# One core: the first expert block taken from the first four token tiles, and later first-layer weights loaded in halves

## The chip, the cores and the metric

The kernel runs on one core of one Trainium2 chip. The metric is the device time of one execution, in microseconds (us). Before the change three runs took 556.01, 558.09 and 558.4 us; their median is 558.09 us. TensorE (PE in the rows, its weight loads PEld) does the matrix products, VectorE (DVE), ScalarE (ACT) and GpSimd (POOL) the rest, and SyncE (SP) issues most of the transfers. Indirect gathers and scatters are issued by GpSimd.

## What is computed

The reference is one step of a hybrid network on 640 tokens (512 noisy tokens of a sample, then 128 of a prompt), 1024 wide, in f32. A mixer (a gated linear recurrence beside gated linear attention) ends in a projection and a residual sum. Then comes a mixture of experts: four groups of four experts, of which every token uses two from one group.

```python
x = x + gate1 * mix
h = rmsnorm(x, norm2_g) * (1.0 + scale2) + shift2
gsel = argmax(h @ router_gw + router_gb)                 # group
topv, topi = top_k(softmax(le[gsel]), 2)                 # two experts of the group
act = silu(h @ w13[e][:, :256]) * (h @ w13[e][:, 256:]) * gate[e]
x = x + gate2 * sum over the two experts of act @ w2[e]
```

A final norm follows. The first weights of an expert are 2 MB (1024 x 512), the second 1 MB (256 x 1024).

## The kernel before

Tokens are worked on in five tiles of 128 rows; the last one holds the prompt. All engines run programs written out by hand, and semaphores order them; an engine takes its instructions in program order, so one that waits holds up all behind it.

**The mixer's end.** For each tile `t` TensorE computes the output projection in two halves of eight steps each (`mix`, L1556), and between the steps it does the routing of the tile before: it transposes the new rows (`turn_rows`, L1516), multiplies them with the router's weights (`router`, `logits`), and, once VectorE has made the choice (`choose`, L2134 on), counts for each token which place it has among those of its expert (`rank`, L1540 and L1542: a triangular product and one with the running sum `csum`). VectorE turns the rank into a selection matrix (`put`, ending at L2181), and `table` (L1548) sums from it, for each expert and place, the number of the token that sits there. After the last tile TensorE has only short routing products left, and `keep_on` (L1613) issues nine fillers whose results nobody reads, three and six.

**Blocks.** The chosen rows are handled in 13 blocks of up to 128 rows. A block belongs to one expert with 96 places; in three of the four waves of experts the last 32 rows are a piece of a shared expert of that wave, so that expert is spread over three blocks. The first wave is chosen after tile 0 (`first_wave`), so its weights are loaded while the mixer still runs. When all five tables are summed, VectorE writes the slots of block 0 to 2 (`slot_tok`, L2286 and L2238, semaphore `routed`), GpSimd gathers the rows of block 0 to 2 (L789) from where SyncE has written them, and TensorE transposes them (`turn_x`, L1637). VectorE and ScalarE each copy one half for block 0 (L2292, L1171).

**A block on TensorE.** `hidden(u)` (L1660, or L1664 in four strips of 32 rows with two weight sets) is the first layer, eight steps; `output(u)` (L1694, L1698) is the second. The loop interleaves them: half of `hidden(u + 1)`, the transposes of block u's activations (L1678), the transposes of block u + 2's rows, the other half, `output(u)`. `gates_by_place` (L1626, 20 small matmuls) brings the gate values to the slots; it stands before the loop. VectorE multiplies by the gate in `activate` (L2392) and adds the result to the residual rows in `add_rows` (L2421, L2425); `gather_residual` (L801) and `put_back` (L807) carry these rows.

**Weights.** Four buffers hold first weights, five hold second weights. SyncE issues the loads in one fixed order: a load waits until the block that used its buffer is done (`hid` for the first weights, `y_done` for the second).

## Time and profile before

| | |
|---|---|
| median of three runs | 558.09 us |
| the execution that was profiled | 556.66 us |
| its span, first to last instruction | 554.9 us |
| TensorE busy | 516.5 us, 93% |
| VectorE busy | 289.5 us, 52% |
| ScalarE busy | 195.0 us, 35% |
| mean granted TensorE clock | 0.985 |

Times of rows count from the span's start. Busy time of TensorE holds modelled ends of matmuls, so neighbouring rows overlap a little; the chain of waits has them without overlap. The granted clock is a share of 2.4 GHz. A transfer's landing is counted from its issue on the engine to its semaphore.

### The profile page before, as it was taken

To read this page: it belongs to the slowest core of one execution; us is meant where nothing else is said; L and a number is where in the kernel's file an instruction comes from. 1 tells how busy PE (TensorE), PEld (TensorE's weight loads), DVE (VectorE), ACT (ScalarE), POOL (GpSimd) and SP (SyncE) were. 2 spreads that over 40 slices of the span, in tenths; PEclk is the share of its full clock that TensorE was granted. 3 is DMA by queue.
4 is the path that set the end of the run, shared out by engine and by line. 5 is a ranking of instruction groups with operands and counts; after the bars stand their busy time and mean duration, and the time that the engine had idled before them with its cause. 6 is when DMAs were issued, how large, how long until landed. Compare 5 with 4: busy or idle time off the path is not lost.

```text
span 554.9 us, 7742 instructions
## 1 busy us (share of the span) xinstructions
PE 516.5 (93%) x2960; PEld 258.8 (47%) x2960; DVE 289.5 (52%) x641; ACT 195.0 (35%) x363; POOL 86.5 (16%) x100
## 2 busy tenths in 40 slices
PE   4999799999999999999999999978999999999980
PEld 3654445554443656556654455443534454333320
DVE  4440853958620394411135645567656666666661
ACT  6422369994331221153342112221000153334450
POOL 4000000000340202000000000004022255452413
PEclk9999999999999999999999999998999999999995
DMA  8996737103770870360002594369989999999611
GB/s 314 379 307 204 229 111 268 39 0 105 275 276 27 237 276 0 91 199 1 0 1 85 182 361 169 146 252 344 363 312 386 417 408 413 398 378 403 205 58 69
DMA packets 63400, 120.52 MB, mean 217 GB/s; under 512 B 11698, under 2 KB 31491, under 8 KB 61699
## 3 DMA queue, kind: packets, MB, share of 16 engines
q1 hardware_dynamic: 55160, 104.23, 52.8%
q0 software_dynamic: 8064, 15.75, 7.8%
q8 instruction: 24, 0.39, 0.3%
q14 instruction: 14, 0.11, 0.1%
q10 hardware_dynamic: 138, 0.04, 0.0%
HBM read 112.36 MB, written 21.27 MB: 241 GB/s over the span
## 4 chain that ended last, share of the span: by engine, by line
PE 57%; DVE 4%; DMA 2%; ACT 1%; issue 1%; SPq 0%; POOL 0%; POOLq 0%; ACTq 0%; DVEq 0%
PE ps L1559 12%; PE ms L1664 11%; PE ps L1236 11%; PE ps L1698 5%; PE ms L1660 5%; PE ps L1694 3%; PE ps L1637 2%; DMA mixT<-h_rows,slot_tok 1%; PE ps L1678 1%; DMA sg<-in_state_gla_dram 1%; PE ps L1492 1%; PE ps L1482 1%; PE ps L1436 1%; PE ps L1516 1%; PE ps L1457 1%
## 5 line engine op out<-in xcount | busy, mean ns | idle before, releaser
L1236 PE MATMUL ps<-r,wring 128*128 128x512 f32 (+1 forms) x512 | 143.8, 437 | 1.4 <-ACT mixT L1014 0.9
L1236 PEld LDWEIGHTS ps<-r,wring 128*128 128x128 f32 x512 | 79.1, 191 | 67.3 <-issue 66.3
L1559 PE MATMUL ps<-wring,mixT 128*128 128x512 f32 x160 | 73.3, 601 | 0.5 <-DVE mixT L2075 0.5
L1664 PE MATMUL ms<-wring,tmp 128*32 128x512 f32 x288 | 65.0, 595 | 0.0
L789 POOL DMA_INDIRECT mixT<-h_rows,slot_tok x13 | 17.1, 1319 | 177.6 <-DVE slot_tok L2238 168.5
L1559 PEld LDWEIGHTS ps<-wring,mixT 128*128 128x128 f32 x160 | 28.9, 190 | 30.2 <-issue 30.2
L1336 PE MATMUL ps<-wring,r 128*128 128x512 f32 x80 | 35.6, 598 | 0.5 <-issue 0.5
L1168 ACT ACTIVATE tmp<-ms 128x256 f32<-128x256 f32 x13 | 5.0, 383 | 76.5 <-PE ms L1664 47.8
L1179 ACT ACTIVATE tmp<-xres 128x512 f32<-128x512 f32 x20 | 12.6, 630 | 33.2 <-DVE xres L2425 33.2
L1336 PEld LDWEIGHTS ps<-wring,r 128*128 128x128 f32 x80 | 14.8, 190 | 19.9 <-issue 19.8
L2421 DVE TENSOR_TENSOR tmp<-ps,tmp 128x512 f32<-128x512 f32 x24 | 16.6, 691 | 13.5 <-PE ps L1698 8.8
L1664 PE MATMUL ms<-r,tmp 128*32 128x512 f32 x144 | 21.6, 594 | 0.4 <-DVE tmp L2292 0.4
L1664 PE MATMUL ms<-tmp 128*32 128x512 f32 x144 | 21.7, 594 | 0.0
L1664 PEld LDWEIGHTS ms<-wring,tmp 128*32 128x32 f32 x288 | 15.7, 110 | 12.5 <-issue 12.1
L1236 PE MATMUL ps<-tmp 128*128 128x512 f32 (+1 forms) x64 | 18.2, 438 | 3.5 <-issue 2.9
L2075 DVE TENSOR_TENSOR mixT<-mixT,gd 128x640 f32<-128x640 f32 x4 | 3.3, 826 | 34.5 <-ACT gd L1107 34.5
L1139 ACT ACTIVATE gd<-xres 128x512 f32<-128x512 f32 x10 | 6.3, 630 | 38.4 <-DVE xres L2115 38.4
L1698 PE MATMUL ps<-mixT,gd 128*32 128x512 f32 x72 | 18.1, 594 | 0.0
L1698 PE MATMUL ps<-wring,gd 128*32 128x512 f32 x96 | 18.1, 592 | 0.0
L807 POOL DMA_INDIRECT residual_rows<-xres,back_row x10 | 9.9, 988 | 51.4 <-DVE xres L2425 51.1
L2425 DVE TENSOR_TENSOR xres<-xres,tmp 128x512 f32<-128x512 f32 x24 | 16.6, 692 | 0.8
L2399 DVE COPY gd<-ps 128x256 f32<-128x256 f32 x13 | 5.5, 425 | 22.0 <-PE ps L1678 20.6
(397 smaller groups left out, 851.2 us busy)
## 6 DMA issues: line engine op xcount, KB each, us to landing
wring<-in_ada_w_dram SPq DMA_DIRECT2D x11, 2048.0 KB, 10.5
wring<-in_exp_w_dram SPq DMA_DIRECT2D x7, 2048.0 KB, 10.8
wring<-in_w_in_dram SPq DMA_DIRECT2D x18, 512.0 KB, 5.3
r<-in_exp_w_dram SPq DMA_DIRECT2D x4, 2048.0 KB, 12.9
wring<-in_exp_w_dram SPq DMA_DIRECT2D x8, 1024.0 KB, 6.8
tmp<-in_exp_w_dram SPq DMA_DIRECT2D x4, 2048.0 KB, 14.1
wring<-in_w_out_dram SPq DMA_DIRECT2D x2, 2048.0 KB, 11.8
vtok<-in_exp_w_dram SPq DMA_DIRECT2D x4, 1024.0 KB, 9.7
```

The lines of the kernel that those rows point to most:

```text
L789: pool.indirect_dma_start(gx[:, b, :], None, h2_d[:, :], rows_at(slot_tok[:, e:e + 1]), bounds_check=N - 1, oob_is_err=False).then_inc(gx_ ...
L1179: A(sq[:, cols], xr[:, u % 3, cols], ACT.Square, accum_out=un[:, h, u:u + 1]).then_inc(z_sum, 1)
L1236: i = mm(d, lhsT, r, start=first, stop=last)
L1336: i = mm(dst[:, 0:512], hT[:, k, t * P:(t + 1) * P], w[:, k, :], start=(k == 0), stop=(k == KD - 1))
L1559: i = mm(product(f"mx{t}")[:, half * 512:(half + 1) * 512], mixT[:, k, t * P:(t + 1) * P], w[:, k, :], start=(k == 0), stop=(k == KD - 1))
L1637: i = nc.tensor.transpose(ps[:, 0, k * P:(k + 1) * P], step_of(gx[:, u % 3, :], k), ident[:, :])
L1660: i = mm(ms[:, b, :], xgT[:, b, k, :], e13[load_slot[own]][:, k, :], start=(k == 0), stop=(k == KD - 1))
L1664: i = mm(ms[r:r + 32, b, :], xgT[:, b, k, r:r + 32], w[:, k, :], start=(k == 0), stop=(k == KD - 1), skip_group_check=True)
L1694: i = mm(ps[:, 2, cols], aT[:, b, k, :], e2_steps[load2_slot[own]][k][:, cols], start=(k == 0), stop=(k == DC - 1))
L1698: i = mm(ps[r:r + 32, 2, cols], aT[:, b, k, r:r + 32], w[:, cols], start=(k == 0), stop=(k == DC - 1), skip_group_check=True)
L2421: tt_(g, ps[:, 2, cols], g, ALU.mult).then_inc(y_taken, 1)
L2425: tt_(xr[:, u % 3, cols], xr[:, u % 3, cols], g, ALU.add).then_inc(z_half, 1)
```

## The change

Block 0 no longer takes 96 places of one expert and 32 of another. It takes the first 64 places of the expert of group 0 and the first 64 of the expert of group 3 of the first wave, and only rows of the first four tiles may sit there: if one of the two has fewer than 64 from these tiles, `fill_up` adds what lacks to the running sum, so tokens of the last tile start at place 64. The places 64 to 95 of the two experts go to the last 32 rows of blocks 1 and 2. Their weights are therefore needed in block 0 and in block 1 or 2.

The rank of tile 3, a count and the table of tile 3 move into the second half of the last tile's projection; VectorE writes block 0's slots there (`early_block`), and GpSimd gathers them at once. Rank, count and table of the last tile move between the steps of block 0's first layer, three fillers follow it, and the first six and last three of before are gone. ScalarE copies both halves of the transposed rows of blocks 0 and 1. The gate matmuls move behind block 1's first layer, and the multiplication by the gate moves from the activations to the result of the second layer (`add_rows`), so the gates are needed later. SyncE loads first weights from the fifth on in two halves, each as soon as the half of the layer that used it is done, with the second weights in another order. GpSimd's residual gather of block 3 waits for block 1's rows to be put back. Some semaphores of the start are merged into one count; that part, the new bounds of `place_rank`, and the second layer's weight choice by strips are left out below.

```diff
@@ -166,16 +166,23 @@
         load_slot = [0, 1, 2, 3, 0, 2, 1, 3, 0, 2, 1, 3, 0, 1, 2, 3]
-        freed_by = [None] * 4 + [0, 1, 2, 2, 3, 4, 5, 6, 7, 8, 9, 9]
+        freed_by = [None] * 4 + [1, 1, 2, 2, 3, 4, 5, 6, 7, 8, 9, 9]
         load2_slot = [0, 1, 2, 3, 4, 0, 2, 1, 3, 4, 0, 2, 1, 3, 0, 4]
-        freed2_by = [None] * 5 + [0, 1, 2, 2, 3, 4, 5, 6, 7, 8, 9]
+        freed2_by = [None] * 5 + [1, 1, 2, 2, 3, 4, 5, 6, 7, 8, 9]
...
+        EARLY = 64
+        early_rows = slice(0, EARLY)
         def block_loads(u):
-            own, wave = block_cols[u], block_cols[u] // NG
-            return load_cols.index(own), load_cols.index(shared_col[wave]) if wave in shared_col else None
+            own, wave = load_cols.index(block_cols[u]), block_cols[u] // NG
+            if wave == 0:
+                a, d = load_cols.index(0), load_cols.index(shared_col[0])
+                return [a, a, d, d] if u == 0 else [own] * 3 + [a if u == 1 else d]
+            return [own] * 3 + [load_cols.index(shared_col[wave]) if wave in shared_col else own]
...
@@ -371,6 +378,11 @@
+        def logits_at(t):
+            return ms[:, 0, t * (NG + NE):(t + 1) * (NG + NE)] if t < NT - 1 else ps[:, 1, 640:640 + NG + NE]
...
@@ -659,6 +669,14 @@
+            def load13_halves(n, e):
+                w = first_weights(e)
+                for half in range(2):
+                    sp.wait_ge(hid, 2 * freed_by[n] + half + 1)
+                    steps = slice(2 * half, 2 * half + 2)
+                    sp.dma_start(pairs(e13[load_slot[n]])[:, steps, :], w[:, steps, :]).then_inc(e13_in[load_slot[n]], 16)
...
@@ -693,15 +711,23 @@
             sp.wait_ge(ordered, 2)
-            for n in range(4, NE):
+            def load2_freed(n, e):
+                sp.wait_ge(y_done, 2 * (freed2_by[n] + 1))
+                load2(n, e)
+            later = [expert_of(n) for n in range(4, 8)]
+            load2(4, later[0])
+            for n in range(4, 8):
+                load13_halves(n, later[n - 4])
+            load2_freed(5, later[1])
+            load2_freed(6, later[2])
+            for n in range(8, NE):
                 e = expert_of(n)
-                if n == 4:
-                    load2(n, e)
-                sp.wait_ge(hid, freed_by[n] + 1)
-                load13(n, e)
-                if n > 4:
-                    sp.wait_ge(y_done, 2 * (freed2_by[n] + 1))
-                    load2(n, e)
+                load13_halves(n, e)
+                if n == 8:
+                    load2_freed(7, later[3])
+                load2_freed(n, e)
...
@@ -781,6 +807,11 @@
+            def gather_early():
+                pool.indirect_dma_start(gx[:, 0, :], None, h2_d[0:NS, :], rows_at(slot_tok[:, 0:1]),
+                                        bounds_check=NS - 1, oob_is_err=False).then_inc(gx_in[0], 16)
...
@@ -794,7 +825,7 @@
                     pool.wait_ge(back_out[u % 3], 16 * (u // 3))
-                if u in (10, 11):
+                if u in (3, 10, 11):
...
@@ -821,10 +852,13 @@
+            pool.wait_ge(early_routed, 1)
+            for i in range(2):
+                pool.wait_ge(h2_out[i], 16 * ST // 2)
+            gather_early()
...
                 pool.wait_ge(h2_out[i], 16 * ((NT - i + 1) // 2))
-            gather(0)
...
@@ -1156,20 +1190,27 @@
+            def take_x(u):
+                for half, turned, taken in ((0, first_turned, first_taken), (1, x_turned, x_taken)):
+                    act.wait_ge(turned, u + 1)
+                    A(xgT[:, u, 4 * half:4 * half + 4, :].rearrange("p k n -> p (k n)"), ps[:, 0, 512 * half:512 * half + 512],
+                      ACT.Copy).then_inc(taken, 1)
+            take_x(0)
...
             def silu_of(u):
-                act.wait_ge(hid, u + 1)
+                act.wait_ge(hid, 2 * u + 2)
...
-            act.wait_ge(x_turned, 1)
-            A(xgT[:, 0, KD // 2:, :].rearrange("p k n -> p (k n)"), ps[:, 0, 512:D], ACT.Copy).then_inc(x_taken, 1)
             silu_of(0)
+            take_x(1)
...
@@ -1588,37 +1629,37 @@
                     logits(t - 1)
-                    mix(t, 1, range(1, 6))
+                    if t == NT - 1:
+                        mix(t, 1, range(1, 4))
+                        pe.wait_ge(summed, 2)
+                        mm(ms[:, 1, 400:400 + NE], ones[:, :], csum[:, NT - 2, :], start=True, stop=True, skip_group_check=True)
+                        rank(t - 1)
+                        mix(t, 1, range(4, 6))
+                    else:
+                        mix(t, 1, range(1, 6))
...
                     mm(ms[:, 1, 384:384 + NE], ones[:, :], csum[:, 0, :], start=True, stop=True, skip_group_check=True)
-                if t:
+                if 0 < t < NT - 1:
...
                     turn_rows(t, 0)
+                    table(t - 1)
...
             router(NT - 1, 0)
-            table(NT - 2)
...
-            def keep_on(n):
+            def keep_going_on(n):
...
-            keep_on(3)
-            rank(NT - 1)
-            pe.wait_ge(summed, 2)
-            mm(ps[:, 1, 512:512 + NE], ones[:, :], csum[:, NT - 1, :], start=True, stop=True, skip_group_check=True).then_inc(counted, 1)
-            table(NT - 1)
-            keep_on(6)
...
@@ -1635,35 +1676,34 @@
                     i = nc.tensor.transpose(ps[:, 0, k * P:(k + 1) * P], step_of(gx[:, u % 3, :], k), ident[:, :])
-                    if u == 0 and k == KD // 2 - 1:
+                    if u < 2 and k == KD // 2 - 1:
...
                 b = u % 2
-                if u == 0:
-                    pe.wait_ge(first_taken, 1)
+                if u < 2:
+                    pe.wait_ge(first_taken, u + 1)
...
                     pe.wait_ge(x_taken, u + 1)
-                own, shared = block_loads(u)
-                pe.wait_ge(e13_in[load_slot[own]], 16 * (own // 4 + 1))
-                if own == 2:
-                    pe.wait_ge(e13_head, 16)
-                if shared is not None:
-                    pe.wait_ge(e13_in[load_slot[shared]], 16 * (shared // 4 + 1))
+                loads = block_loads(u)
+                for n in sorted(set(loads)):
+                    pe.wait_ge(e13_in[load_slot[n]], 16 + 32 * (n // 4))
+                    if n == 2:
+                        pe.wait_ge(e13_head, 16)
...
                 for k in ks:
-                    if u == 0 and k == KD // 2:
-                        pe.wait_ge(x_taken, 1)
-                    if shared is None:
-                        i = mm(ms[:, b, :], xgT[:, b, k, :], e13[load_slot[own]][:, k, :], start=(k == 0), stop=(k == KD - 1))
+                    if u < 2 and k == KD // 2:
+                        pe.wait_ge(x_taken, u + 1)
+                    if len(set(loads)) == 1:
+                        i = mm(ms[:, b, :], xgT[:, b, k, :], e13[load_slot[loads[0]]][:, k, :], start=(k == 0), stop=(k == KD - 1))
...
                     for r in range(0, P, 32):
-                        w = e13[load_slot[own if r < CAP else shared]]
+                        w = e13[load_slot[loads[r // 32]]]
...
                                skip_group_check=True)
-                if k == KD - 1:
+                if k in (KD // 2 - 1, KD - 1):
...
@@ -1681,28 +1721,34 @@
             turn_x(0)
-            hidden(0, range(KD))
+            hidden(0, range(0, 2))
+            rank(NT - 1)
+            pe.wait_ge(summed, 3)
+            mm(ps[:, 1, 512:512 + NE], ones[:, :], csum[:, NT - 1, :], start=True, stop=True, skip_group_check=True).then_inc(counted, 1)
+            hidden(0, range(2, 4))
+            table(NT - 1)
+            hidden(0, range(4, KD))
+            keep_going_on(3)
             turn_x(1)
-            gates_by_place()
...
@@ -1712,6 +1758,8 @@
                     hidden(u + 1, range(KD // 2, KD))
+                if u == 0:
+                    gates_by_place()
...
@@ -2164,12 +2212,17 @@
                     V.tensor_copy(csum[:, 0, :], r16[:, 2, 0, :]).then_inc(summed, 1)
-                elif t == NT - 1:
+                elif t >= NT - 2:
...
             rank, over, base, beyond, pos, unit = (rt2[:, n, :] for n in range(6))
+            lack = load_key
+            def early_ends(row):
+                return by_group(row)[:, ::NG - 1, :]
...
@@ -2178,8 +2231,17 @@
                 link(V.tensor_reduce(mine, oh_scr[:, :, t, :], AX.X, ALU.add))
+                if t == NT - 2:
+                    link(ts_(early_ends(lack), early_ends(ms[:, 1, 400:400 + NE]), -1.0 / P, EARLY / P, ALU.mult, ALU.add))
...
+            def fill_up():
+                dve.wait_ge(summed, 2)
+                link(stt(early_ends(lack), early_ends(lack), 0.0, early_ends(in_wave[:, 0, :]), ALU.max, ALU.mult))
+                link(tt_(early_ends(csum[:, NT - 2, :]), early_ends(csum[:, NT - 2, :]), early_ends(lack), ALU.add))
...
@@ -2234,12 +2296,27 @@
                 src = shared_col[wave]
+                if wave == 0:
+                    chain(V.tensor_copy(dst_rows(slice(CAP, P), 1), src_rows(slice(EARLY, CAP), 0)))
+                    return V.tensor_copy(dst_rows(slice(CAP, P), 2), src_rows(slice(EARLY, CAP), src))
...
+            def early_block():
+                gather_table(NT - 2)
+                by_wave(tok_rows[:, 0:NG], tok_sum, slice(0, 1), wave_scr[:, 0:1, :])
+                chain(ts_(slot_tok[early_rows, 0:1], tok_rows[early_rows, 0:1], float(N), None, ALU.add))
+                ts_(slot_tok[EARLY:P, 0:1], tok_rows[early_rows, NG - 1:NG], float(N), None, ALU.add).then_inc(early_routed, 1)
+            def late_gate_row():
+                dve.wait_ge(rows_in[1], 16 * 4)
+                link(tt_(rows[1][3], rows[1][3], rows[0][3], ALU.subtract))
...
@@ -2270,10 +2347,14 @@
                     first_wave()
+                if t == NT - 1:
+                    fill_up()
+                    early_block()
...
                 normed_rows(t)
-            gather_table(NT - 2)
+                if t == NT - 2:
+                    late_gate_row()
...
@@ -2283,18 +2364,23 @@
             by_wave(tok_rows[:, 0:NG], tok_table, slice(0, 1), wave_scr[:, 0:1, :])
-            chain(V.tensor_copy(slot_tok[0:CAP, 0:NG], tok_rows[0:CAP, 0:NG]))
+            chain(V.tensor_copy(slot_tok[0:CAP, 1:NG], tok_rows[0:CAP, 1:NG]))
...
             later_waves()
-            link(tt_(rows[1][3], rows[1][3], rows[0][3], ALU.subtract))
-            dve.wait_ge(first_turned, 1)
-            V.tensor_copy(xgT[:, 0, 0:KD // 2, :].rearrange("p k n -> p (k n)"), ps[:, 0, 0:512]).then_inc(first_taken, 1)
...
+            def activate(u):
+                b = u % 2
+                dve.wait_ge(silu, u + 1)
+                if u >= 2:
+                    dve.wait_ge(a_turned, u - 1)
+                tt_(act_sb[:, b, :], sact[:, b, :], ms[:, b, DE:2 * DE], ALU.mult).then_inc(act_ready, 1)
+            activate(0)
...
@@ -2418,7 +2498,8 @@
                     dve.wait_ge(y_done, 2 * u + h + 1)
-                    tt_(g, ps[:, 2, cols], g, ALU.mult).then_inc(y_taken, 1)
+                    e = block_cols[u]
+                    stt(g, ps[:, 2, cols], slot_gate[:, e:e + 1], g, ALU.mult, ALU.mult).then_inc(y_taken, 1)
...
@@ -2433,17 +2514,20 @@
-            activate(0)
-            decode(slice(0, NE), link)
-            dve.sem_inc(decoded, 1)
...
                 take_a(u)
-                row_gates(u)
+                if u:
+                    row_gates(u)
...
                 activate(u + 1)
+                if u == 0:
+                    gates_of_places()
+                    decode(slice(0, NE), link)
+                    dve.sem_inc(decoded, 1)
+                    row_gates(u)
```

## Rows read from the trace of the kernel before

**Rows 1.** The page's first line.

```profile
span 554.9 us, 7742 instructions
```

**Rows 2.** Busy time by stretch: stretch, length, each engine's busy time, granted clock, DMA share, GB/s.

```profile
420.00:440.00 20.00, 20.00 (x85) 9.33 (x84) 12.09 (x26) 0.77 (x2) 7.07 (x6) 1.00 1.01 406
```

**Rows 3.** TensorE's waits, 383 to 536 us: total, times, longest.

```profile
PE ms L1664 <- DVE tmp L2292: 0.4, 1, 0.4
```

**Rows 4.** The chain of waits at the hand-over: start, length, what.

```profile
358.41 4.38 PE ps L1559 x10
362.79 0.13 PE ms L1540 x2
362.92 0.22 PE ms L1542 x2
363.14 0.48 PE ps L1516 x4
363.63 1.73 PE ps L1559 x4
...
377.01 5.15 DMA mixT<-h_rows,slot_tok
...
382.20 0.76 PE ps L1637 x4
...
383.06 0.70 DVE tmp L2292
...
383.80 7.08 PE ms L1664 x64
...
392.03 2.15 PE ps L1626 x20
394.19 3.57 PE ms L1664 x32
...
402.78 3.43 PE ps L1698 x32
```

**Rows 5.** VectorE's timeline: start, length, engine, line, operation, idle time before.

```profile
361.67 0.17 DVE L2170 TENSOR_TENSOR tmp<-tmp 128x16 f32<-128x16 f32 x1
...
363.62 0.42 DVE L2181 TENSOR_TENSOR tmp<-place_rank,tmp 128x256 f32<-128x256 f32 x1
...
372.32 0.17 DVE L2160 TENSOR_TENSOR tmp<-tmp 128x16 f32<-128x16 f32 x1
...
374.78 0.17 DVE L2284 SCALAR_TENSOR_TENSOR tmp<-ms,tmp 128x16 f32<-128x16 f32 x1 [0.54 <-PE ms L1548]
...
375.60 0.50 DVE L2238 CAST slot_tok<-tmp 32x1 int32<-32x1 f32 x3
...
394.23 0.22 DVE L2255 TENSOR_TENSOR tmp<-ps,tmp 128x64 f32<-128x64 f32 x1 [0.93 <-PE ps L1626]
...
399.31 1.28 DVE L2413 SCALAR_TENSOR_TENSOR tmp<-qk,tmp 128x1024 f32<-128x1024 f32 x1
...
404.57 0.69 DVE L2421 TENSOR_TENSOR tmp<-ps,tmp 128x512 f32<-128x512 f32 x1 [0.82 <-PE ps L1698]
...
408.60 0.19 DVE L2369 TENSOR_TENSOR cnt<-cnt 128x16 f32<-128x16 f32 x1
```

**Rows 6.** ScalarE's timeline: its copy of half of block 0's rows.

```profile
383.47 0.60 ACT L1171 ACTIVATE tmp<-ps 128x512 f32<-128x512 f32 x1 [8.96 <-PE ps L1637]
```

**Rows 7.** Stretches of 0.5 us: length, TensorE busy, granted clock, DMA share, GB/s.

```profile
366.50:367.00 0.50, 0.14 (x1) 1.00 0.00 0
...
375.00:375.50 0.50, 0.50 (x2) 0.50 1.04 344
...
378.50:379.00 0.50, 0.50 (x3) 1.00 0.82 336
```

**Rows 8.** Landings of the row gathers (L789), then of the residual gathers (L801).

```profile
DMA to landing us min/median/max: 4.6/8.1/10.9
DMA to landing us min/median/max: 4.2/8.3/9.1
```

74 lines of the change are left out of this document (33 added, 41 removed).

## The prediction

> **What bounds the kernel now.** I read five views in this order. First the page: the span is 554.9 us [rows 1], and the execution that was profiled took 556.66 us, 1.8 us of it around the span. Then the busy time by stretches: once the expert blocks run, TensorE is busy for all 20.00 us of 420 to 440, VectorE for 12.09 us, and the DMA share is 1.01 at 406 GB/s [rows 2]. The waits of that stage say the same from the other side: between 383 and 536 us TensorE waited for 0.4 us, and that was the first block's copy [rows 3]. So the block stage is TensorE's own work, one block after another, and no weight load, gather or VectorE step ends last in it. What can be gained is the time at which this stage begins. Next, the chain of waits through the place where the mixer's last token tile hands over [rows 4]: TensorE ends the last projection at 363.63 + 1.73 = 365.36 and starts the first expert block's first layer at 383.80. In these 18.4 us the chain runs through VectorE's routing, then 5.15 us of the gather of block 0's rows, 0.76 us of transposes and 0.70 us of copy. Last, the timelines of VectorE and ScalarE and the granted clock give the prices of the steps [rows 5 to 7].
>
> **The change part by part.** All sums are made against the profiled execution.
>
> *The last mixer tile gets longer.* Into the second half of its projection go one count matmul, the rank of tile 3 two steps earlier, and the table of tile 3. The tile's logits are out at 358.41; a step costs 4.38 / 5 = 0.876 us [rows 4], so three steps end at 361.04. There the count must wait for the running sum of tile 3, which VectorE writes at 361.67 + 0.17 = 361.84 [rows 5]: a new wait of 0.80 us. Behind it on TensorE's queue stand all the rest of the tile, and so VectorE's residual of the last half tile. Count 0.22 us (two matmuls of the shape of L1542), rank 0.13 + 0.22 = 0.35 (moved, not added), two steps 1.75, transposes 0.48, table 0.35 (four small matmuls, as the rank's), two steps 1.73. The projection ends at 366.7 instead of 365.36: 0.80 + 0.22 + 0.35 = 1.37 us later. This moves the routing of the last tile by as much; its choice comes at 372.32 + 0.17 + 1.37 = 373.9.
>
> *Block 0 becomes ready early.* VectorE's placing of tile 3 takes 0.90 us from the rank's end (363.14 to 363.62 + 0.42), plus one new small operation of about 0.2: 363.5, before the table's place on TensorE at 364.6. The table's sum, the two group operations and two casts are five of the seven operations that today run from 374.78 to 376.10; I take 0.95 us from 365.3, so the early slots stand at 366.25. That is before the residual at 366.7, so it delays nothing there. GpSimd then needs 0.91 us (376.10 to 377.01 today): gather from 367.15. Its landing is bounded by 4.2 us (the shortest of the residual gathers) and 5.15 us (today's first gather) [rows 4, 8]. A 1 MB half of a weight load is issued in the middle of it, so I take 4.7: 371.85. Then 0.76 for four transposes, 0.60 for ScalarE's copy [rows 6] in place of VectorE's 0.70, and 0.14 of hand-overs: the first layer starts at 373.35, 10.45 us earlier than now.
>
> *But the next block is not ready as early.* This is where most of the 10.45 us goes. The rank and the table of the last tile now stand between the steps of block 0 (64 matmuls in 7.08 us, so 0.885 a step). Two steps to 375.12 (choice at 373.9: no wait), rank and count 0.57 to 375.69, two steps to 377.46 (placing done at 376.4: no wait), table result at VectorE at 378.12. Six operations of 0.19 us each (1.32 / 7) give slots at 379.26, and 0.91 later the gather of block 1 starts at 380.17. With 5.15 us it lands at 385.3. Block 0's first layer is over at 381.35 already, the three fillers run in the wait, and TensorE stands until the gather lands. With 0.76, 0.60 and hand-overs again, block 1's first layer starts at 386.85, against 394.19: 7.34 us earlier. The gate matmuls, 2.15 us at 392.03, used to stand before this point and now stand before block 0's second layer, so they come back. That layer starts at 386.85 + (402.78 - 394.19) + 2.15 = 397.59, against 402.78: **5.19 us** earlier. From there on the order on TensorE is that of before.
>
> *What could be late after that.* VectorE makes the gates after the gate matmuls. That work runs from 394.23 to 400.59 today and holds some 0.9 us that now goes elsewhere, so about 5.4; then come the rows of block 0 and the unit counts (404.57 to 408.79, some 4.0 without its waits) [rows 5]. An estimate from these rows: 397.6 + 9.4 + 0.4 for block 1's copy = 407.4. TensorE asks for it at 409.4. The cover is 2 us; if it were gone each further microsecond would cost one. The residual gather of block 3 now also waits until block 1's rows have been put back, which holds GpSimd's queue, with the later gathers behind it, for about the 8 us that such a transfer takes [rows 8]. A block takes some 12 us of TensorE (8.59 + 3.43 [rows 4]) and the gather is issued more than a block before its rows are added, so I count nothing; without that cover it would cost some 8 less what VectorE can wait.
>
> *Weight loads in halves, weights of block 0 kept for block 1, new order of the second weights.* No wait of TensorE on a load exists [rows 3], so the halves remove nothing that can be seen. They let the first megabyte go one half layer (3.57 us) earlier. The slot that is kept longer holds up one load: its halves may go at 390.4 and 395.4 (half and end of block 1's first layer), where today it may go when block 0's is over, at 390.9. It is needed two blocks later. I price this at nothing; with the DMA share at 1.01 the cost if the cover failed is the landing time past the need. The gate product moved from one VectorE instruction to another (the 0.69 us of L2421 [rows 5]) and the subtraction of the gate rows is done a tile earlier, where VectorE waits for the next half tile; the merged semaphores of the start change no count of instructions that matters: zero for all three.
>
> *The clock.* Today nine fillers stand in the hand-over. Even so, after a stretch in which TensorE had mostly waited for the routing, its granted clock fell to 0.50, the 1.2 GHz level, near 374.9; it was back at 1.00 by 378.5, while the fillers ran [rows 7]. The fillers alone paid for that. In the changed kernel nothing fills 366.7 to 373.35 but four short groups, and what runs next is the first layer. A fall as long as the one in the rows, about 3.5 us, would take at most 1.7 us from a fully busy engine, and nothing if it falls in the wait. I take 1.0, because part of it covers waiting. This delays the table of the last tile and all behind it. The Trainium skill, in TensorE: Matmul & The Clock Gate, Part 1, says the same against the change: throttled is the default, and only activity releases it. The trace agrees, with the 0.50.
>
> The sum: 5.19 - 1.0 = **4.2 us**, 552.5 us against the profiled 556.66. The median of the runs shown is 558.09, 1.4 above the profiled run, and nothing here says why; I put half of that on: **553.2 us**.
>
> The Trainium skill, in DMA: Bandwidth & Descriptors, Anatomy of one DMA, gives a landing of 2.0 us plus size over 436 GB/s. For the 0.5 MB of a gather that is 3.2 us as an estimate, and the sum by it would be about 3.2 us more gain. The 5.15 us in the rows decides against it.
>
> **Rivals.**
> - *No clock loss, short gathers.* Both gathers at 4.2 us give 0.5 and 0.95 more, and no fall gives 1.0 more: gain 6.6, 550.8 us. For it: the DMA share is 0.00 just before the early gather starts [rows 7]. Against it: the median landing is above 8 us [rows 8], and six of the nine fillers have gone.
> - *The clock falls twice,* a second time in the wait for block 1's rows: gain 4.2 - 1.7 = 2.5, 554.9 us. For it: that wait is some 3.5 us with only eight transposes in it. Against it: the three fillers right before.
> - *Given back later:* VectorE's two microseconds of cover, or the residual gather of block 3, does not hold. Two to four microseconds come back: about 556.5 us. For it: VectorE now has gate work, row work and counting in one go. Against it: 8 of 20 us are idle on VectorE in a normal stretch [rows 2].
> - *Slower: block 1's gather lands behind the weights.* The load of block 2's first weights, 2 MB, waits for block 0's gather and so leaves several us earlier, and it may be in flight when block 1's gather starts. The longest gather in the trace took 10.9 us [rows 8]. That is 5.75 more than taken, and with TensorE idle so long the second clock fall comes with it: 553.2 + 5.75 + 1.7 = 560.7 us. The point where it decides is a landing of 9.4 us. Against it: today's first gather took 5.15 with a DMA share of 0.8 to 1 around it [rows 4, 7]; the long ones come with other gathers queued ahead.
> - *It does what it says but for nothing:* block 0 early, block 1 no earlier. That would need slots for block 1 at today's 376.10 plus the whole 7.08 us of block 0; the table stands after half of it. I give this nothing of its own.
>
> **How the numbers follow.** Forecast 0.60; no loss 0.13; two falls 0.14; given back 0.08; slower 0.05. About 0.5% is what a measurement can tell from no change: 2.8 us, so "faster" means below 555.3 us. Faster: 0.60 less 0.02 for its edge, 0.13, and half of two falls: 0.78. Same: 0.17. Slower: 0.05. The range for 8 in 10 is 550 to 557 us: below, the no-loss case with a little to spare; above, the given-back case. The forecast's own range is 551 to 555.
>
> **What would show it.** Right: the first layer of block 0 begins about 10 us earlier against the mixer's end, TensorE then waits for the gather of block 1 (about 2 us before its transposes), block 0's second layer begins 4 to 5 us earlier, and from there to the end the two traces run in parallel. A granted clock of 0.50 over part of block 0's first layer would confirm the fourth term. Wrong: a TensorE wait on a weight load or on VectorE's copy of block 1, a gather of block 1 that takes over 9 us, or a last mixer tile longer by much more than 1.4 us.

## The result, and the profile after

The changed kernel takes 565.95 us (median of four runs, 562.38 to 567.55), the kernel before 557.05 us in the same rounds. The ratio is 1.0151, with an interval of 1.0092 to 1.021. The change was forecast to gain 4.2 us; it loses 8.9 by the medians. The profiled execution took 565.1 us, against 556.66 before, 8.4 us more; the sums below are made against these two.

Four views place the loss. The first is the page's first line, 8.1 us longer than [rows 1]:

```profile
span 563.0 us, 7770 instructions
```

Next, the busy time by stretches of the changed kernel (columns as in [rows 2]). The normal stretch is as before: TensorE is busy for all 20 us, at the same transfer rate. The other rows are the hand-over, where the clock answers to [rows 7]:

```profile
420.00:440.00 20.00, 20.00 (x86) 9.38 (x85) 12.17 (x25) 0.77 (x2) 6.32 (x6) 1.00 1.02 402
366.50:369.90 3.40, 1.69 (x14) 0.57 (x12) 2.08 (x3) 1.23 (x4) 1.24 (x1) 1.00 0.23 29
369.90:375.00 5.10, 1.72 (x12) 1.15 (x13) 3.85 (x18) 0.54 (x3) 0.00 (x0) 0.50 1.00 402
375.00:378.50 3.50, 3.50 (x20) 1.73 (x22) 0.00 (x0) 2.48 (x3) 0.00 (x0) 0.50 0.96 344
378.50:380.20 1.70, 1.70 (x10) 0.17 (x2) 0.00 (x0) 0.00 (x0) 0.00 (x0) 0.53 1.06 395
380.20:384.00 3.80, 3.80 (x34) 1.83 (x38) 1.53 (x9) 1.60 (x3) 0.00 (x0) 1.00 1.00 385
```

Before, the granted clock stood at 0.50 for about 3.5 us. Now it stands there for some 10 us, from 369.9 to 380.2. TensorE had been busy for 1.69 of the 3.40 us before it fell.

The chain of waits through the hand-over (start, length, what) answers to [rows 4]:

```profile
361.92 0.40 PE ms L1635 x2
...
365.37 1.83 PE ps L1600 x4
...
367.35 7.16 DMA mixT<-h_rows,slot_tok
...
374.55 1.98 PE ps L1678 x8
376.53 3.57 PE ms L1704 x16
...
380.90 1.85 PE ms L1704 x16
382.75 0.56 PE ms L1589 x4
...
385.16 4.68 DMA mixT<-h_rows,slot_tok
...
391.31 3.64 PE ms L1704 x32
...
399.92 2.35 PE ps L1667 x20
402.27 3.12 PE ps L1738 x25
```

Block 0 does start earlier, at 376.53 against 383.80. But its second layer starts at 402.27 against 402.78: 0.5 us remains of the forecast gain. So nothing is lost at the front. The loss is a hundred microseconds later, and TensorE's waits from 383 to 546 us show it in one line (total, times, longest; [rows 3] had 0.4 us in all):

```profile
PE ms L1704 <- DMA wring<-in_exp_w_dram: 6.5, 1, 6.5
PE ps L1678 <- DMA mixT<-h_rows,slot_tok: 0.9, 1, 0.9
PE ps L1738 <- DVE gd L2479: 0.5, 1, 0.5
PE ms L1704 <- ACT tmp L1197: 0.2, 1, 0.2
```

The chain of waits puts it at the first half of block 10's first layer (32 of its 64 matmul records): a 1 MB half of its first weights is issued at 485.08 and lands 21.29 us later.

```profile
485.08 21.29 DMA wring<-in_exp_w_dram
506.37 0.25 issue
506.62 5.21 PE ms L1704 x32
511.82 0.43 PE ps L1718 x2
```

In the chain of the kernel before, the same half layer starts 6.1 us sooner and takes 3.43:

```profile
500.52 3.43 PE ms L1664 x32
503.95 0.44 PE ps L1678 x2
```

The busy time by stretches has the granted clock at 0.53 behind the wait:

```profile
506.60:510.00 3.40, 3.38 (x20) 0.98 (x24) 0.00 (x0) 0.00 (x0) 0.00 (x0) 0.53 1.03 415
```

So this half layer ends 7.9 us later than before (511.82 against 503.95). With some 0.2 us behind it and 0.3 us around the span, that is the 8.4.

The loads of the block stage have become slow. The issues of weight loads into that buffer between 380 and 510 us (count, size, median us to landing) were these before:

```profile
wring<-in_exp_w_dram SPq DMA_DIRECT2D x6, 2048.0 KB, 10.4
wring<-in_exp_w_dram SPq DMA_DIRECT2D x4, 1024.0 KB, 9.8
```

and are these after:

```profile
wring<-in_exp_w_dram SPq DMA_DIRECT2D x16, 1024.0 KB, 18.0
```

The same 1 MB takes almost twice as long, with the same bytes moved per second (402 to 415 GB/s against 406). The median alone does not explain the wait, since halves that are issued sooner also wait longer behind other loads: in a run below without a wait for weights (a_oldplaces) the same sixteen loads still need 15.2 us. More is seen when one load's landing is taken apart. A load raises its semaphore 16 times, and the profile counts 16 transfer engines; each report is read here as one engine's share. The trace does not say which engine a report comes from. For the second weights that are issued near 476 us these are the times of the reports (us from the span's start, sorted):

```
before    484.0 484.3 484.4 484.7 484.8 484.9 485.0 486.1 | 487.0 487.2 487.4 487.7 488.2 488.6 488.8 489.5
after     481.3 481.3 481.3 481.4 481.4 481.7 481.7 482.4 | 495.2 495.4 495.8 496.0 496.0 496.1 496.4 497.3
```

Eight shares are in sooner than before, the other eight come 13 us behind them. A number that sums this up is the pause between the eighth and the ninth of 16 reports. Over the loads issued from 380 to 510 us whose reports are all in the trace, its largest value is 2.1 us before and 12.8 after. In the changed kernel it grows from block to block: for second weights, which have a semaphore to themselves (the halves of first weights share one, so their reports mix), issued at 418, 430, 453, 464 and 477 us, it is 2.6, 5.1, 9.0, 11.3 and 12.8 us, some 2 us more with each block of 12 us.

### The profile page after: what moved, and what is told of

Read it like the earlier page. It is cut to its first block, busy times and chain, and to the rows that moved or that the text cites. A ratio compares the mean times of both kernels' runs of the same rounds, so it can differ in the third digit from the quotient of the medians.

```text
span 563.0 us, 7770 instructions
## 1 busy us (share of the span) xinstructions
PE 516.3 (92%) x2950; PEld 256.7 (46%) x2950; DVE 288.8 (51%) x645; ACT 196.6 (35%) x366; POOL 86.4 (15%) x101
## 4 chain that ended last, share of the span: by engine, by line
PE 53%; DMA 7%; DVE 3%; ACT 1%; issue 1%; SPq 0%; POOL 0%; POOLq 0%; DVEq 0%; ACTq 0%
PE ps L1600 11%; PE ps L1277 11%; PE ms L1704 10%; PE ms L1700 5%; PE ps L1738 4%; DMA wring<-in_exp_w_dram 4%; PE ps L1733 2%; PE ps L1678 2%; DMA mixT<-h_rows,slot_tok 2%; DMA sg<-in_state_gla_dram 1%; PE ps L1718 1%; PE ps L1533 1%; PE ps L1523 1%; PE ps L1477 1%; PE ps L1557 1%
## 5 line engine op out<-in xcount | busy, mean ns | idle before, releaser
L1704 PE MATMUL ms<-wring,tmp 128*32 128x512 f32 x288 | 68.7, 614 | 0.2 <-ACT tmp L1197 0.2
L1704 PE MATMUL ms<-r,tmp 128*32 128x512 f32 x144 | 32.5, 657 | 6.5 <-DMA wring<-in_exp_w_dram 6.5
L812 POOL DMA_INDIRECT mixT<-h_rows,slot_tok x1 | 1.2, 1243 | 156.0 <-DVE slot_tok L2313 156.0
L2502 DVE SCALAR_TENSOR_TENSOR tmp<-ps,tmp 128x512 f32<-128x512 f32 x24 | 18.0, 750 | 12.5 <-PE ps L1738 7.8
L1277 PE MATMUL ps<-tmp 128*128 128x512 f32 (+1 forms) x64 | 19.9, 469 | 3.5 <-issue 2.9
L1678 PE MATMUL ps<-ident,mixT 128*128 128x128 f32 x104 | 15.6, 295 | 3.7 <-DMA mixT<-h_rows,slot_tok 3.7
L832 POOL DMA_INDIRECT xres<-residual_rows,slot_tok x13 | 14.4, 1108 | 23.2 <-issue 14.9
```

Of the source, the lines that this page charges most:

```text
L832: pool.indirect_dma_start(xr[:, u % 3, :], None, xacc_d[:, :], rows_at(slot_tok[:, e:e + 1]), bounds_check=N - 1, oob_is_err=False).then_i ...
L1277: i = mm(d, lhsT, r, start=first, stop=last)
L1678: i = nc.tensor.transpose(ps[:, 0, k * P:(k + 1) * P], step_of(gx[:, u % 3, :], k), ident[:, :])
L1704: i = mm(ms[r:r + 32, b, :], xgT[:, b, k, r:r + 32], w[:, k, :], start=(k == 0), stop=(k == KD - 1), skip_group_check=True)
L2502: stt(g, ps[:, 2, cols], slot_gate[:, e:e + 1], g, ALU.mult, ALU.mult).then_inc(y_taken, 1)
```

## Experiments

Two theories were open. *Places* (P in the expectations): the diff also changes the bounds with which `place_rank` deals an expert's rows out to the 128 places, from (0, 96) and (96, 128) to (0, 64), (64, 96) and (96, 128). An expert has 80 rows on average (640 tokens with two experts each, 16 experts). Before, these were spread over places 0 to 95; now 64 of them stand densely in places 0 to 63, and places 64 to 95 are half empty. By these bounds places 0 to 63 hold 56 of an expert's 80 rows before and 64 after. If a half of the places belongs to a half of the transfer engines, the row transfers load one half more, and its share of each weight load comes late. *Loads* (L): the rival is that the halves and their new order did it.

**The numbering alone, in the kernel before** (b_split).

```diff
-            for lo, hi in ((0, CAP), (CAP, P)):
+            for lo, hi in ((0, 64), (64, CAP), (CAP, P)):
```

> The kernel before with one line of the change: the places of an expert are numbered in three ranges (0 to 63, 64 to 95, 96 to 127) instead of two (0 to 95, 96 to 127). Theory P (places): the first 64 tokens of every expert now sit in partitions 0 to 63 and the empty places in 64 to 95, so the row gathers and scatters load half of the transfer engines more than the other half; weight loads finish late on that half. Then this kernel, otherwise the old one, waits for the weights of block 10 too: +4 to +9 us (561 to 566 us), second part of a load landing 15 to 22 us after issue, against 16.4 at most before. Theory L (the loads in halves and their new order cause the wait): no change, 555.5 to 558.5 us, longest landing as before.

Measured: 562.56 us, ratio 1.0119 (1.0077 to 1.0161). The kernel before, with one line changed and no other part of the change, now waits for weights:

```profile
PE ms L1664 <- DMA wring<-in_exp_w_dram: 4.0, 1, 4.0
```

and the place is block 10 again, half clock included:

```profile
484.31 18.79 DMA wring<-in_exp_w_dram
...
503.34 5.21 PE ms L1664 x32
```

With loads of unchanged size and order, 1 MB lands after 14.0 us in place of 9.8 (median of the same four loads). The largest pause between the halves is 9.2 us; it grows from 0.5 us for the load at 417 us to 9.0 for the one at 464. The numbering alone is enough to make a loss of this kind, here 5.3 us.

**The change without the numbering** (a_oldplaces). Block 0 leaves out part of its two experts' rows here, since these no longer all stand in the places that it copies; its time is not that of a whole result.

```diff
-            for lo, hi in ((0, EARLY), (EARLY, CAP), (CAP, P)):
+            for lo, hi in ((0, CAP), (CAP, P)):
```

> The changed kernel with the two old ranges of places. Block 0 then leaves out some of its rows (its early slots hold places whose tokens are not known yet), the work per block stays. Theory P: the wait of about 6.5 us on the weights before block 10 is gone and with it the clock fall behind it (1.6 us): 556 to 559 us. Theory L: the wait stays, 563 to 567 us.

Measured: 556.46 us, ratio 1.0003 (0.998 to 1.0026), and no wait for weights, although the halves, their order and the slot kept longer are all in it. So the loss comes and goes with the numbering. The profiled execution, the fastest of its ten (554.22 us), shows block 0's second layer at 399.76, 3.0 us ahead of before.

**First weights whole, in the old order** (a_wholeloads).

```diff
-            for n in range(4, 8):
-                load13_halves(n, later[n - 4])
-            load2_freed(5, later[1])
...
+            for n in range(4, NE):
+                e = expert_of(n)
+                if n == 4:
+                    load2(n, e)
+                sp.wait_ge(hid, 2 * freed_by[n] + 2)
+                load13(n, e)
+                if n > 4:
+                    sp.wait_ge(y_done, 2 * (freed2_by[n] + 1))
+                    load2(n, e)
...
```

> The changed kernel with the first weights loaded whole and all weights in the order of before. Theory P: the wait before block 10 stays or grows, since a whole load leaves when the slot is free, 5 us later for its first half: 564 to 569 us. Theory L: the wait is gone, 556 to 559 us.

Measured: 569.95 us, ratio 1.0259 (1.0211 to 1.0307), with two waits in place of one:

```profile
PE ms L1696 <- DMA wring<-in_exp_w_dram: 7.8, 2, 4.4
```

The loads in halves and their order make the loss smaller, not larger. Together with a_oldplaces this takes the rival out.

**TensorE kept busy through the last tile's end** (a_fill): does the clock take the front's gain?

```diff
...
+            def fill(n):
+                for _ in range(n):
+                    mm(ps[:, 2, 0:P], ident[:, :], ident[:, :], start=True, stop=True, skip_group_check=True)
             router(NT - 1, 0)
+            fill(7)
             turn_rows(NT - 1, 1)
+            fill(5)
             router(NT - 1, 1)
+            fill(3)
             logits(NT - 1)
+            keep_going_on(3)
```

> The changed kernel with fillers on TensorE in the idle gaps between the last projection and block 0. For the first half of the loss (block 0 starts 7 us earlier but the second layer only 0.5 us earlier). Theory C (clock): the first two steps of block 0 and its transposes ran at 1.2 GHz; with fillers the granted clock stays 1.00 from 367 to 383 us, the two steps take 1.8 instead of 3.6 us, block 0's second layer starts 2 to 2.5 us earlier against the mixer's end, and as the wait on weights later is set by the transfers, the end moves by less: 562 to 565 us. Rival (the clock does not matter here because the gather of block 1 waits for other things): second layer at the same time, 563 to 567 us.

Measured: 565.38 us, ratio 1.0151 (1.0097 to 1.0205): no gain. The clock stays at 1.00 as expected, but the 2 to 2.5 us at block 0's second layer missed: it starts at 402.27, as without the filling, which is the rival's outcome. The chain shows both why the clock mattered and why it did not:

```profile
367.80 7.84 DMA mixT<-h_rows,slot_tok
375.68 0.76 PE ps L1687 x4
377.11 1.92 PE ms L1713 x16
...
384.07 5.77 DMA mixT<-h_rows,slot_tok
...
391.31 3.64 PE ms L1713 x32
```

The first two steps take 1.92 us at the full clock where they took 3.57, and block 1's gather is issued 1.1 us earlier. It then takes 5.77 us instead of 4.68, and block 1 starts at 391.31, as without the filling. In this kernel what the clock gave went into a longer gather, at a DMA share of 1.00 where it was 0.84; that the weights beside it made it longer is what the next run tests.

**The first megabyte behind the last tile's rows** (a_latehead): what makes the early gather so long?

```diff
-                    sp.dma_start(pairs(e13[load_slot[2]])[:, 0:KD // 4, :], w[:, 0:KD // 4, :]).then_inc(e13_head, 16)
                 sp.wait_ge(h2_ready, t + 1)
...
+            sp.dma_start(pairs(e13[load_slot[2]])[:, 0:KD // 4, :], w[:, 0:KD // 4, :]).then_inc(e13_head, 16)
             sp.dma_start(pairs(e13[load_slot[2]])[:, KD // 4:, :], w[:, KD // 4:, :]).then_inc(e13_in[load_slot[2]], 16)
```

> The changed kernel, but the first 1 MB of the third expert's first weights is issued behind the last tile's rows, not ahead of them. If the early gather lasted 7.16 us (4.7 were forecast) because this transfer shared its stretch, it lasts 4.5 to 5.2 us here, block 0's first layer starts about 2 us sooner, and block 1's, which waits on its own gather, by no more than 0.5. If it lasted that long for its own sake (64 + 64 rows behind a late start of traffic), it stays at 6.7 to 7.8. Either way the wait for weights near 500 us stays, so the time is 564.5 to 566.5.

Measured: 565.29 us, ratio 1.0131 (1.0089 to 1.0173).

```profile
368.47 4.37 DMA mixT<-h_rows,slot_tok
...
383.47 7.62 DMA mixT<-h_rows,slot_tok
```

The early gather takes 4.37 us with no weights beside it, against 7.16. But the weights that were moved now meet block 1's gather, which goes from 4.68 to 7.62. One megabyte costs either gather about 3 us, so this trades one for the other. The expectation that block 1 would gain up to 0.5 us missed: block 1 starts at 392.56, later than the 391.31 without the move; the 2.8 us won on the early gather are lost on block 1's (2.9), and 1.1 us come from the tile's end, which was later in this execution. The clock then fell a second time, in the wait for block 1's rows: the first half of block 1's first layer took 5.05 us there instead of 3.64.

**Halves that alternate** (a_swap): blocks 4, 6, 7, 9 and 11 take places 64 to 127 into rows 0 to 63 and the other way round.

```diff
+            V.tensor_copy(slot_tok[0:64, NG + 1:NE:2], tok_rows[64:P, NG + 1:NE:2])
+            link(V.tensor_copy(slot_tok[64:P, NG + 1:NE:2], tok_rows[0:64, NG + 1:NE:2]))
...
-            return [own] * 3 + [load_cols.index(shared_col[wave]) if wave in shared_col else own]
+            shared = load_cols.index(shared_col[wave]) if wave in shared_col else own
+            return [own, shared, own, own] if upper_first(block_cols[u]) else [own] * 3 + [shared]
...
```

> The changed kernel, but blocks 4, 6, 7, 9 and 11 (odd columns) take their places the other way round: places 64 to 127 of the table in rows 0 to 63 and places 0 to 63 in rows 64 to 127, so that the fuller half of the rows alternates between the two halves of the transfer engines. Theory P (the dense places 0 to 63 load one half of the engines with rows, and that half delivers its share of every weight load late): the two halves even out over neighbouring blocks, the wait for weights near 500 us falls from 6.5 to under 2 us, and the time to 556 to 560. If the lateness is not one of a half (the number of rows, their order, or the copies of the shared experts make it), nothing evens out: wait over 5 us, 564 to 567.

Measured: 556.14 us, ratio 0.9984 (0.9956 to 1.0012). The largest pause between the halves falls to 2.9 us. In the profiled execution, which at 560.58 us lies 4.4 above the median, a wait for weights of 2.4 us is left, above the 2 that theory *places* named.

**Alternating halves with the fillers, and with the late megabyte as well** (a_swap_fill, a_swap_all; the edits are those above).

> The kernel with the alternating halves, and with TensorE kept busy on an unused bank through the end of the last tile. By theory P, and by the small gain of the same filling work before (about 0.5 us): 555.5 to 559.5, within 1 us of the kernel with the alternating halves alone. If the late weights hid a larger gain of the clock, 3 us below it.

> Alternating halves, filling work, and the 1 MB of weights behind the last tile's rows, together. If all three front terms that were mis-sized come back (gather 2.5 us, clock 2.4 us) and the weights are in time: block 0's second layer starts at 398 to 399.5 and the time is 552 to 555. If block 1's gather still sets the start of block 1: second layer of block 0 at 401 to 402 and 555 to 558.

Measured: 557.87 us, ratio 1.0004 (0.9983 to 1.0025), and 558.01 us, ratio 1.0005 (0.9985 to 1.0025). Neither shows a wait for weights in its profile, and neither gains, since block 1's gather lasts 7.20 and 7.67 us in them. The 552 to 555 of the first outcome for a_swap_all missed; its second layer of block 0, at 401.95, is that of the second. For a_swap_fill the range held, but not the "within 1 us" of a_swap: its median is 1.7 above.

**Block 1's rows ahead of the fourth expert's weights** (a_swap_rows, with fillers; a_swap_rows_nofill, without).

```diff
             for i in range(2):
                 sp.wait_ge(h2_out[i], 16 * ((NT - i + 1) // 2))
+            sp.wait_ge(gx_in[1], 16)
             load13(3, first[3])
```

> The kernel with alternating halves, filling work and the late 1 MB, and one wait more: the fourth expert's first weights (2 MB) are issued only when block 1's rows have landed. If block 1's gather lasted 7.67 us because these 2 MB and the rest of the third expert's weights shared its stretch, it lasts 4.3 to 5.2 us here, block 0's second layer starts at 398.5 to 400 instead of 401.95, and the time is 552 to 555.5, provided that the later weights have 2 us to spare. If the weights have nothing to spare, a wait on weights comes back after 400 us, and the time is 556 to 560.

> The same without the filling work. If the clock is worth the 1.6 to 2 us by which the first two steps of block 0 differ between its two levels (3.57 against 1.92 us), 1.5 to 2.5 us slower than with it; if block 1's gather sets the start of block 1 in both and is released only by the place table behind those steps, the same 1.5 to 2; if the wait is set elsewhere, within 0.5.

Measured: 556.12 us, ratio 0.998 (0.9956 to 1.0004), and 555.82 us, ratio 0.9976 (0.9949 to 1.0002). The chain with fillers:

```profile
370.92 2.03 PE ps L1662 x6
372.95 0.48 PE ps L1693 x4
...
381.06 4.07 DMA mixT<-h_rows,slot_tok
...
397.56 3.57 PE ps L1753 x32
...
480.36 17.34 DMA wring<-in_exp_w_dram
```

Block 1's gather takes 4.07 us, and the second layer of block 0 starts at 397.56. That is the front which the prediction had summed up: 5.2 us ahead of before. But the wait for weights is back with 2.5 us, and most of the rest goes there. The fillers gain nothing, against the 1.5 to 2.5 us that were expected (second layer at 397.56 with, 397.21 without): the transposes of block 0's rows stand behind the last three of them (six matmul records) until 372.95, whereas without the fillers they start at 370.35.

**Places in strips of 32** (a_strips, and a_strips_rows with the late megabyte and the wait on `gx_in[1]`, without fillers). Ranks 0 to 63 go to places 0 to 31 and 64 to 95, ranks 64 to 95 to places 32 to 63, so places 0 to 63 hold 48 of an expert's 80 rows, and the 32 after them with the shared expert's piece the rest of the block.

```diff
-            for lo, hi in ((0, EARLY), (EARLY, CAP), (CAP, P)):
-                ...
+            for lo, first, step in ((0, 0, 16), (64, 8, 16), (32, EARLY, 8), (CAP, CAP, 8)):
+                nc.gpsimd.iota(place_rank[:, lo:lo + 32].rearrange("p (q j) -> p q j", j=4), pattern=[[1, 8], [step, 4]],
+                               base=first, channel_multiplier=0, allow_small_or_imprecise_dtypes=True)
...
-                return [a, a, d, d] if u == 0 else [own] * 3 + [a if u == 1 else d]
+                return [a, d, a, d] if u == 0 else [own] * 3 + [a if u == 1 else d]
...
```

> The changed kernel with its places in strips of 32: ranks 0 to 63 go to places 0 to 31 and 64 to 95, ranks 64 to 95 to places 32 to 63, and block 0 takes its two experts in alternate strips. Each half of the 128 places then holds one full and one thin strip in every block. Theory P with halves of the places (0 to 63, 64 to 127) behind halves of the transfer engines: the wait for weights near 500 us falls from 6.5 us to under 1.5, and the time to 555 to 558. If it is not the halves but each run of 32 places that has engines of its own, the full strips still load them with 64 rows: wait over 4 us, 562 to 566. The Trainium skill, in DMA: Bandwidth & Descriptors, The descriptor swizzle, puts places p and p + 32 of one half on the same engine; by it the first outcome.

> The strips, with the first 1 MB of the third expert's first weights behind the last tile's rows, and with the fourth expert's first weights held until block 1's rows have landed (no filling work). With alternating halves this front gave a second layer of block 0 at 397.2 us and then a wait of 2.2 us for weights. If that wait came from what the halves still differ by from block to block, it falls under 1 us and the time is 553 to 555.5 (ratio 0.992 to 0.997). If it comes from the bytes held back at the start, it stays at 2 to 3 us: 555 to 557.

Measured for the strips alone: 555.84 us, ratio 0.9964 (0.9945 to 0.9984). For the strips with rows ahead of weights: **551.49 us, ratio 0.9888 (0.9862 to 0.9914)**, faster than both kernels. There is no wait for weights in either. TensorE's waits from 383 to 546 us in the last one are

```profile
PE ps L1739 <- DVE gd L2484: 0.5, 1, 0.5
PE ps L1679 <- DMA mixT<-h_rows,slot_tok: 0.4, 1, 0.4
PE ms L1705 <- ACT tmp L1198: 0.2, 1, 0.2
```

and its chain, from both gathers to block 10:

```profile
367.23 4.25 DMA mixT<-h_rows,slot_tok
...
381.93 4.18 DMA mixT<-h_rows,slot_tok
...
398.55 3.57 PE ps L1739 x32
...
496.42 3.43 PE ms L1705 x32
```

Block 0's second layer is 4.2 us ahead of before, and block 10's first layer (496.42 against 500.52) still 4.1. This execution, the slowest of its five at 552.78 us, is 3.9 below the profiled one of before. The largest pauses between the eighth and the ninth report, and the longest times from the first report to the last, all kernels side by side (us):

```
                    pause   first to last   wait for weights
before                2.1             6.2               none
b_split               9.2            12.5                4.0
after                12.8            16.0                6.5
a_oldplaces           4.0             9.5               none
a_wholeloads          8.5            13.7                7.8
a_fill               12.3            16.4                6.2
a_latehead           12.6            15.3                5.3
a_swap                2.9            11.3                2.4
a_swap_fill           2.3             7.6               none
a_swap_all            2.3             7.4               none
a_swap_rows           2.4            10.1                2.5
a_swap_rows_nofill    1.7            10.6                2.2
a_strips              0.8             3.9               none
a_strips_rows         0.6             5.9               none
```

The five kernels whose dense half stays on one side have pauses of 8.5 or more, and all five waited for weights, 4.0 to 7.8 us. With alternating halves the pause is about as small as in the kernel before, though three of these five kernels waited. The second column orders them all: every kernel with a load that took 10.1 us or more from its first report to its last waited for weights, and none with 9.5 or less did, a narrow margin. The strips put the shares closest together. By theory *places* both of their waits came out, but the time of a_strips_rows lies below the 553 to 555.5 that were expected. It differs from a_swap_rows_nofill in the numbering alone, so the bytes held back at the start, which are the same in both, are not what made that kernel wait 2.2 us; its shares were still 10.6 us apart, against 5.9.

## Why the prediction was wrong

**Weight loads "priced at nothing": the step that failed.** It rested on [rows 3], no wait on a load before, and priced the halves, their order and the slot kept longer. These were in fact harmless: a_oldplaces has all three and no wait for weights. What it did not price is the edit that stands beside them, the bounds of `place_rank`. The working that was missing can be done from what stood there. An estimate, from the reference and [rows 2]: 1280 rows of 4 KB in 13 blocks are 98 a block, each moved three times (gathered, its residual gathered, put back or given out), 1.2 MB; 16 experts of 3 MB over 13 blocks are 3.7 MB. That is 4.9 MB a block, 12 us at 406 GB/s, and a block takes some 12 us of TensorE. The transfers had nothing to spare. With 64 of the 98 rows on one half, that half carries 0.79 + 1.85 = 2.63 MB at 203 GB/s: 13.0 us, one microsecond late with every block, while the other half, with 34 rows, needs 11.2. From block 3 to block 9 that is seven blocks; the wait at block 10 was 6.5 us, closer than such sizes warrant. That the lateness adds up block by block is in the trace: the pause grows by some 2 us a block, where these sizes give 1.8. The DMA share of 1.01 was cited but not weighed: TensorE and the transfer engines were full at the same time, and only one of the two was taken for the bound.

That it goes by halves of the places was shown by the strips: with 64 dense places in 0 to 31 and 64 to 95 the lateness vanishes, with the same 64 in 0 to 63 it is there. The Trainium skill, in DMA: Bandwidth & Descriptors, The descriptor swizzle, states it: a transfer to 128 partitions puts partitions 0 to 63 on engines 0 to 7 and 64 to 127 on engines 8 to 15, with partitions p and p + 32 of a half on the same engine. The traces agree, with pauses of 12.8 us for the one numbering and 0.8 us for the other. By that rule the dense half spoke against the change before it ran. What is full in a half, its engines or their way into memory, no run here separates.

**The early gather, 4.7 us: mis-sized by 2.5.** It took 7.16 us, because the megabyte that SP issues 0.7 us behind it (at 368.07) shared its stretch. Without it the gather takes 4.25 to 4.37 (a_strips_rows, a_latehead). The prediction had named that megabyte and allowed half a microsecond for it. Its side sum for gathers of 3.2 us is off as well: against 4.7 and 5.15 that makes 3.45 us, not 3.2; nothing rests on it.

**The clock, 1.0 us: mis-sized.** The half clock lasted some 10 us instead of 3.5 and covered the transposes (1.98 us) and two steps of block 0 (3.57 against 1.92 us). Against the sum that put block 1's gather at 380.17 it was issued at 385.16. Of these 5.0 us, 2.5 are the early gather, 0.2 the tile's end, and the other 2.3 in the main the slower transposes and steps. The missing fillers were seen, the length was not. It was read from one trace, and it varies: with the old hand-over and all nine fillers the clock stood at 0.50 for 3.4 us in the kernel before and from 366.6 to 380.3 us in b_split, and in a_wholeloads, whose early gather took 7.00 us, for 6.8. What sets it is open. a_fill shows that the 1.1 us won back at the gather's issue were lost again inside the gather.

**What held.** The new wait of the count (0.80 us foreseen; it starts at 361.92, foreseen 361.84); the longer tile (its projection ends 1.84 us later, foreseen 1.37); the table behind the first steps, and block 1's gather as what sets the start of block 1; the gates that come back (2.35, foreseen 2.15); VectorE's cover, since no wait of TensorE on its copy of block 1 appeared. The front's sum was right as a sum of what the order of work allows: with the weights held back from both gathers the second layer came to 397.56 (a_swap_rows), against 397.59 foreseen. That it fits to 0.03 us is luck: block 1's gather was issued 0.9 us later than foreseen and was 1.1 us shorter, and a_strips_rows came to 398.55.

**The rivals.** The slower one had the right kind of cause, rows and weights in each other's way, and a price near the right one (5.75 + 1.7 us, against 7.9 at block 10), but the wrong place: block 1's gather took 4.68 us in the changed kernel. It came nearest in a_latehead and a_swap_all (7.62 and 7.67 us) and nowhere reached the 9.4 at which it was to decide. "The clock falls twice" did come, but behind the weights and not in the wait for block 1's rows, whose first half layer took 3.64 us. "No clock loss, short gathers" fell with the 0.50 and the 7.16 us. "Given back later" named VectorE and the residual gathers; what took it was a weight load. With 0.05 on slower, the chances left no room for a resource that both [rows 2] and [rows 7] showed full.

## What to carry to other kernels

Where the transfer share stands at 1.0, ask for each edit which transfer engines its bytes go through, not only how many bytes: renumbering rows or partitions is a change to the transfers, even when it reads like bookkeeping. A median of landing times shows that loads are slow; the sixteen reports of a single load show how far its shares lie apart. An early start is worth only what the next transfers let through: hold back bulk loads until the rows that gate the next step have landed.

## What the runs showed of the hardware

Rows gathered densely into places 0 to 63 make half of the shares of the weight loads late. The changed kernel's second weights issued at 464, 477 and 489 us land 20 to 22 us after their issue, while the first eight of their 16 shares are in after 6 to 9 us. One megabyte in the stretch of a 0.5 MB row gather lengthens it by about 3 us (4.37 to 7.16, 4.68 to 7.62). And the cost of a wait for weights of 6.5 us is over 8: the granted clock falls to 0.50 in it, and the half layer that follows takes 5.21 us instead of 3.43.
